# First attention: the queries' roots spread by DMA like the keys', all six query tiles placed during projected tiles 16 and 17

## The chip, the cores and the metric

The kernel runs on one core of one Trainium2 chip. The metric is device time in microseconds (us) of one execution; the kernel before was run three times, at 1268.03, 1268.10 and 1268.12 us, median 1268.1.

## The reference, cut to what matters

One inference step of a two-layer encoder, with 256 prompt rows and 64 sample rows (320 in all) of width 1024. Layer 0 is a half feed-forward, a differential attention of six heads beside an attention over a memory, and another half feed-forward; then come shared keys and values and a second layer. What matters here is the start of layer 0's attention, where queries and keys are normalised per head half of 64:

```python
def rms_norm(x, g):
    y = xf * lax.rsqrt(jnp.mean(xf * xf, axis=-1, keepdims=True) + EPS)
    return (y * g.astype(jnp.float32)).astype(x.dtype)
...
q, k, v, qm = jnp.split(hn @ p['w_in'], [SELF_WIDTH, 2 * SELF_WIDTH, 3 * SELF_WIDTH], axis=-1)
q = rms_norm(q.reshape(B, S, H_A, 2, HEAD_DIM), p['g_q'])
k = rms_norm(k.reshape(B, S, H_A, 2, HEAD_DIM), p['g_k'])
```

## The kernel before, in words

Everything is kept transposed: features on the 128 partitions, the 320 rows along the free axis. Each fp32 product is made of three matmuls on split operands (a high part and a rest): high weights with high input, high weights with the input's rest, the weights' rest with high input (lines 523 to 525). SyncE loads pairs of weight blocks (1 MB each) into `raw[0]` and `raw[1]`; ScalarE copies a block to its high part (`split_hi`, L1168), VectorE subtracts to get the rest (`split_lo`, L1609) and thereby releases TensorE (`lo_ready`) and SyncE's next load. Every engine has its program written out in order by hand, and engines meet only at semaphores.

The stage `pa` projects layer 0's input into 20 tiles of [128, 320]: tiles 0 to 5 are keys, 6 to 11 queries, 12 to 17 values, 18 and 19 the memory's queries. One pass of the loop on an engine is called j here, as in the code. Tile j uses slot (j // 2) % 2 of the weights, so tiles 12, 13 and 16, 17 use slot 0, and 14, 15 and 18, 19 slot 1. The blocks of tiles 14 and 15 are split by VectorE at its j = 11, those of tiles 16 and 17 at j = 13, those of tiles 18 and 19 at j = 15. TensorE writes tile j into one of four banks and may run up to four tiles ahead of VectorE, which drains each tile (L1713) and counts `acc_free`. VectorE's pass is: drain, then what the function `after_pa` adds, then the split, then a root if one is due.

For the norms, ScalarE and GpSimd square each tile, TensorE sums the squares into one row per head half (L549, L551), and ScalarE (Ln, Exp, Square, Identity) and VectorE (`head_root`, L1639) make of these sums 12 rows of inverse roots. To scale a tile, two of these rows have to be spread over 64 partitions each. There are two ways to do so:

- **By DMA** (`mkv0`, `mkv1`, `pa_k`, `kv`): ScalarE's queue writes the roots to a tensor in HBM (`rows_to_memory`, L1210) at its j = 9, and at j = 10 reads them back in two DMAs, each spreading over 64 partitions (`rows_from_memory`, L1219), into `early_rows`, which is the tile `pt`. VectorE then scales tiles in place (`head_scale`, L1654), once both DMAs have landed (`d_rows`). For the six keys it does so two at a time at j = 13, 14 and 15.
- **By matmul** (`pa_q`, `pa_m`, `pb_m`): VectorE also splits the roots into `rs` (L1648, L1649), and TensorE multiplies `rs` by a selecting matrix into an auxiliary bank, one matmul per tile (`head_broadcast`, L564). VectorE scales from that bank (`query_tile`, then `query_blocks`, L1661), two instructions for a tile, one for each half of the partitions, and writes the queries into the blocks of `qz`.

The roots of `pa_q` are made at ScalarE's j = 13 and VectorE's j = 14. TensorE spreads queries 0 and 1 after tile 16, 2 and 3 after tile 17, 4 after tile 19 and 5 in the attention's first unit; VectorE places them in the same order. Ahead of tile 19 TensorE waits until tile 17 is drained (L1050) and then issues the scores of the attention's unit 0 (L769 to L772) and two turns of values into the two auxiliary banks (L571); two more turns stand inside tile 19, at its input blocks k = 4 and k = 6 (`within_pa`), and each waits until VectorE or ScalarE has taken an earlier one (`take_slot`, L1668). VectorE's `maxima` of unit 0 (L1836) and these takes follow its drain of tile 18. After tile 19 the attention runs nine units.

Of the kernel before, what the change touches and what calls it, by code (L numbers as in the profile page):

```python
# [20 lines left out]
F32 = mybir.dt.float32  # L21
# [59 lines left out]

AUX0 = {"mkv0": 0}
AUX0["mkv1"] = AUX0["mkv0"] + 2
AUX0["pa_q"] = AUX0["mkv1"] + 2
AUX0["pa_v"] = AUX0["pa_q"] + 4
AUX0["pa_q4"] = AUX0["pa_v"] + 5
AUX0["pa_m"] = AUX0["pa_q4"] + 2
AUX0["kv"] = AUX0["pa_m"] + 2
AUX0["dec"] = AUX0["kv"] + 1 + 6 + 1


ROWS = {"mkv0": (0, 2, N_MEM), "mkv1": (1, 2, N_MEM), "pa_k": (2, 6, R), "kv": (3, 6, R)}
SCALED = {"mkv0": 0, "mkv1": 2, "pa_k": 4, "kv": 10}
AUX0["pb_m"] = AUX0["dec"] + 2

# [65 lines left out]
def encoder_kernel(nc, a):  # L161

    ctx = ExitStack()
    with ctx:
# [3 lines left out]
        def sem(name):  # L168
            return ctx.enter_context(nc.semaphore(name))
# [98 lines left out]
        lf8_hi = sb("lf8_hi", [P, 3 * H_B + P], F32R)  # L268
        lf8_lo = sb("lf8_lo", [P, 3 * H_B + P], F32R)
        zT = qk[0:H_B, 13, :]  # L270
        rows_out = nc.dram_tensor("rows_out", [4, 12, R], F32, kind="Internal").ap()
        scratch = nc.dram_tensor("bias_scratch", [64, H_A, NREL + 1], F32, kind="Internal").ap()

        banks = [ctx.enter_context(nc.psum_tensor(f"bank{i}", [P, 512], F32)) for i in range(6)]
# [25 lines left out]
        def row_tile(hn, j):  # L300
            n, tiles, w = ROWS[hn]
            return rows_of(hn)[:, j * w:(j + 1) * w]
# [94 lines left out]
        d_rows_out = sem("d_rows_out")  # L397
        d_rows = sem("d_rows")
        k_scaled = sem("k_scaled")

        const_loads = [(select, a["select"]), (late, a["late"]), (hot, a["hot"]), (table, a["table"]),
                       (lamv, a["lamv"])]
# [110 lines left out]
        def _(pe):  # L513
# [44 lines left out]
            def head_broadcast(hn, f0, w, tiles=None):  # L558

                idx, s_n, _ = HNORM[hn]  # L560
                pe.wait_ge(hr_ready, idx + 1)
                for n, j in enumerate(range(s_n) if tiles is None else tiles):
                    wait_aux(f0 + n)
                    mm(aux[(f0 + n) % 2][:, 0:w], pair_of(j), rs[:, 0:w], start=True, stop=True  # L564
                       ).then_inc(aux_ready, 1)
# [158 lines left out]
            def attention(layer):  # L724
# [132 lines left out]
                def between():  # L857

                    pe.wait_ge(pt_first, u0 + step[0] + 1)
                    pe.wait_ge(pt_second, u0 + step[0] + 1)  # L860
# [2 lines left out]

                def run_heads_first():
                    pe.wait_ge(acc_free, TILE0["pa"] + 20)
                    scores(1)
                    for i in range(len(units)):
                        step[0] = i
                        turns_of(i)
                        scores(i + 2)  # L870
                        if i == 0:
                            between()
                            head_broadcast("pa_q", AUX0["pa_q4"] + 1, R, [5])
                        if i in (2, 3):
                            between()
                            head_broadcast("pa_m", AUX0["pa_m"] + i - 2, R, [i - 2])
                        if i == 7:
                            head_stat("sub", 5, R)
                        values(i)
                        if i == 8:  # L880
                            sub_rows(range(4))
                        if i == 0:
                            head_stat("pa_m", 0, R)
                            head_stat("pa_m", 1, R)
                        if i == 2:
                            head_stat("sub", 0, R)
                        if 2 <= i <= 5:
                            head_stat("sub", i - 1, R)
# [134 lines left out]
            def left_mkv(d):  # L1023
# [8 lines left out]
                if d % 2 == 0:  # L1032
# [7 lines left out]
            ffn_out("out0", left_mkv)  # L1040


            aux_by = [[AUX0["pa_q4"] + 1] + [AUX0["pa_q4"] + 2] * 2 + [AUX0["pa_m"] + 1] + [AUX0["kv"]] * 5,
                      [AUX0["pb_m"] + 2] * 9]
            scores_a, attention_a, rows_a = attention(0)
            scores_b, attention_b, _ = attention(1)
# [1 line left out]
            def before_pa(j):  # L1048
                if j == 19:

                    pe.wait_ge(acc_free, TILE0["pa"] + 18)
                    pe.wait_ge(aux_free, AUX0["pa_q"] + 1)
                    pe.wait_ge(d_cache_a, 64)
                    scores_a(0)
                    turn_slot(AUX0["pa_v"], vT, [(v, 0, P, v * P) for v in range(4)])
                    turn_slot(AUX0["pa_v"] + 1, vT, [(v, P, P, v * P) for v in range(4)])
# [6 lines left out]
                    turn_slot(AUX0["pa_v"] + 3, vT, [(4 + v, c * P, P, (2 * c + v) * P) for c in range(2) for v in range(2)])  # L1063

            def after_pa(j):
                if 16 <= j < 18:
                    head_broadcast("pa_q", AUX0["pa_q"] + 2 * j - 32, R, [2 * j - 32, 2 * j - 31])
                if j == 19:
                    turn_slot(AUX0["pa_v"] + 4, vT, [(4 + v, 2 * P, 64, v * P) for v in range(2)])
                    head_broadcast("pa_q", AUX0["pa_q4"], R, [4])  # L1070

            projection("pa", R, [("pa_k", 0, 2), ("pa_q", 6, 2)], 20, after=after_pa, before=before_pa,
                       within=within_pa)
# [81 lines left out]
        def _(act):  # L1155
# [56 lines left out]
            def rows_from_memory(hn):  # L1212

                n, tiles, w = ROWS[hn]
                act.wait_ge(d_rows_out, 16 * (n + 1))
                for e in range(2):
                    src = bass.AP(rows_out.tensor, (12 * n + e) * R, [[0, HD], [2 * R, tiles], [1, w]])
                    dst = rows_of(hn)[HD * e:HD * e + HD, :]
                    act.dma_start(dst.rearrange("p (t r) -> p t r", t=tiles), src).then_inc(d_rows, 16)  # L1219
# [306 lines left out]
            def key_rows(hn):  # L1526
                def after(j):
                    if j == 9:
                        rows_to_memory(hn)
                    if j == 10:  # L1530
                        rows_from_memory(hn)
                return after

            def before_last(j):
# [59 lines left out]
        def _(dve):  # L1594
# [56 lines left out]
            def head_scale(hn, dst, g, tiles):  # L1651
                dve.wait_ge(d_rows, 32 * (ROWS[hn][0] + 1))
                for j in tiles:
                    stt(out=dst(j), in0=dst(j), scalar=g(j), in1=row_tile(hn, j), op0=ALU.mult, op1=ALU.mult  # L1654
                        ).then_inc(k_scaled, 1)
# [28 lines left out]
            def query_tile(f, src, t, name):  # L1684
                dve.wait_ge(aux_ready, f + 1)
                query_blocks(src, t, hgain(name), aux[f % 2])
# [127 lines left out]
            def attention(layer):  # L1814
# [96 lines left out]
                def run_heads_first():  # L1911
                    f = AUX0["pa_v"]
                    take_slot(f + 4, vrow[0:64, 2, 512:768], 64, 0, 256)
                    query_tile(AUX0["pa_q4"], qk[:, 4, :], 4, "qa")
                    maxima(1, 0)
                    maxima(1, 1)
                    for i in range(len(units)):
                        if i < 8:
                            copy_second(i)
                        invert(i + 1, 0)  # L1920
                        maxima(i + 2, 0)
                        invert(i + 1, 1, i in (6, 7))
                        if i == 0:
                            query_tile(AUX0["pa_q4"] + 1, qk[:, 5, :], 5, "qa")
                        if i in (2, 3):
                            query_tile(AUX0["pa_m"] + i - 2, qk[:, 10 + i, :], 4 + i, "qm0")
                        maxima(i + 2, 1)
                        if i == 7:
                            out_tile(7)
                            head_root("sub", R)  # L1930
                        if i != 7:
                            out_tile(i)
                        if i == 8:
                            sub_scale(range(6))
                            for t in (4, 5):
                                dve.wait_ge(sub_hi, t + 1)
                                tt(mixlo[:, t, :], out_tile_of(t), f32(mixhi[:, t, :]), ALU.subtract).then_inc(sub_rest, 1)
                        if i == 1:
                            head_root("pa_m", R)
                        if i in HALF_AT:  # L1940
                            split_half("wo0", HALF_AT[i])
                        if i == 8:
                            split_half("wo0", 2)
                            split_half("wo0", 3)
# [76 lines left out]
            def hgain(name):  # L2021
                return gain[:, HGAIN[name]:HGAIN[name] + 1]
# [50 lines left out]
            maxima_b, inverse_b, attention_b = attention(1)  # L2073

            def after_pa(j):
                if 13 <= j < 16:
                    head_scale("pa_k", lambda k: qk[:, 6 + k, :], lambda k: hgain("ka"), [2 * j - 26, 2 * j - 25])
                if 16 <= j < 18:
                    dve.wait_ge(zeroed, 1)
                    for q in (2 * j - 32, 2 * j - 31):  # L2080
                        query_tile(AUX0["pa_q"] + q, qk[:, q, :], q, "qa")
                if j == 18:
                    maxima_a()
                    for c in range(2):
                        take_slot(AUX0["pa_v"] + c, vrow[:, c, 0:512], P, 0, 512)
# [393 lines left out]
```

## Time and profile before

| what | value |
|---|---|
| median of three runs | 1268.1 us |
| the profiled execution's own time | 1268.2 us |
| its span | 1266.2 us |
| TensorE busy | 1256.4 us (99%) |
| VectorE busy | 748.7 us (59%) |
| ScalarE busy | 561.1 us (44%) |
| GpSimd busy | 187.4 us (15%) |

The span is that from the first to the last instruction of one profiled execution; its own time is 2.0 us longer. Matmuls are pipelined, so that one can begin before the last has ended: what counts for the path is the distance from one start to the next. PE is TensorE, DVE VectorE, ACT ScalarE, POOL GpSimd, SP SyncE.

### The profile page before, as it was taken

The page shows a single profiled execution, that of the slowest core. Times are in us where ns is not written, and L with a number is a line of the kernel's source. Part 1 is how long each engine was busy: PE and PEld are TensorE (multiplying, and loading weights), DVE is VectorE, ACT ScalarE, POOL GpSimd, SP SyncE. Part 2 cuts the span into 40 slices and gives each one's busy share as a digit, 9 for nine tenths or more (in the row PEclk, how much of TensorE's full clock was granted, in tenths as well). Part 3 has the DMA queues.
Part 4 walks back from the last instruction along what each step waited for, and adds up shares of the span by engine and source line. Part 5 has one row for each costly group of instructions (what it writes and reads, how often), then busy time and mean ns, then how long its engine had stood idle before and what let it go on. Part 6 is the DMA issues. An engine that isn't in the chain of part 4 may idle for free.

```text
span 1266.2 us, 22363 instructions
## 1 busy us (share of the span) xinstructions
PE 1256.4 (99%) x8756; PEld 1238.8 (98%) x8756; DVE 748.7 (59%) x1127; ACT 561.1 (44%) x829; POOL 187.4 (15%) x206
## 2 busy tenths in 40 slices
PE   9999999999999999999999999999999999999999
PEld 9999999999998999999999999999997899999999
DVE  7766575554777656564544775654456765556433
ACT  6543453344376543433353444333355754343322
POOL 0120021146143000000132000001134420000000
PEclk9999999999999999999999999999999999999999
DMA  8364445646214444454454534355440134444343
GB/s 307 136 180 136 166 144 162 209 168 196 102 35 162 139 162 137 161 179 142 139 176 144 198 134 165 133 166 164 157 166 34 69 133 167 138 160 136 134 141 129
DMA packets 41069, 190.17 MB, mean 150 GB/s; under 512 B 4592, under 2 KB 15248, under 8 KB 25904
## 3 DMA queue, kind: packets, MB, share of 16 engines
q1 hardware_dynamic: 37296, 183.43, 42.3%
q0 software_dynamic: 1184, 3.13, 1.2%
q10 hardware_dynamic: 2528, 2.77, 0.9%
q8 instruction: 42, 0.69, 0.2%
q14 instruction: 19, 0.16, 0.0%
HBM read 182.38 MB, written 6.94 MB: 150 GB/s over the span
## 4 chain that ended last, share of the span: by engine, by line
PE 98%; ACT 1%; DVE 1%; DMA 0%; issue 0%; SPq 0%; DVEq 0%; ACTq 0%
PE bank L523 30%; PE bank L525 30%; PE bank L524 30%; PE bank L937 1%; PE bank L760 1%; PE bank L799 1%; PE bank L802 1%; PE bank L769 1%; PE outs L549 0%; PE outs L836 0%; PE outs L551 0%; DMA x<-in_xT 0%; PE bank L571 0%; ACT ew L1349 0%; PE outs L533 0%
## 5 line engine op out<-in xcount | busy, mean ns | idle before, releaser
L523 PE MATMUL bank<-xhi,whi 128*128 128x320 f32 (+1 forms) x1760 | 545.6, 310 | 1.1 <-DVE wlo L1999 0.9
L525 PE MATMUL bank<-xhi,wlo 128*128 128x320 f32 (+1 forms) x1760 | 543.0, 309 | 0.0
L524 PE MATMUL bank<-xlo,whi 128*128 128x320 f32 (+1 forms) x1760 | 543.0, 309 | 0.0
L1609 DVE TENSOR_TENSOR wlo<-raw,whi 128x2048 fp32r<-128x2048 f32 (+1 forms) x176 | 361.6, 2054 | 236.8 <-ACT whi L1168 236.6
L1168 ACT ACTIVATE whi<-raw 128x2048 fp32r<-128x2048 f32 (+1 forms) x177 | 304.4, 1720 | 327.6 <-PE bank L525 321.9
L523 PEld LDWEIGHTS bank<-xhi,whi 128*128 128x128 f32 x1760 | 330.5, 188 | 3.6 <-issue 1.9
L524 PEld LDWEIGHTS bank<-xlo,whi 128*128 128x128 f32 x1760 | 330.6, 188 | 0.5
L525 PEld LDWEIGHTS bank<-xhi,wlo 128*128 128x128 f32 x1760 | 330.5, 188 | 0.0
L523 PE MATMUL bank<-hhi,whi 128*128 128x320 f32 x704 | 217.7, 309 | 0.0
L525 PE MATMUL bank<-hhi,wlo 128*128 128x320 f32 x704 | 217.5, 309 | 0.0
L524 PE MATMUL bank<-hlo,whi 128*128 128x320 f32 x704 | 217.5, 309 | 0.0
L524 PEld LDWEIGHTS bank<-hlo,whi 128*128 128x128 f32 x704 | 132.2, 188 | 0.0
L523 PEld LDWEIGHTS bank<-hhi,whi 128*128 128x128 f32 x704 | 132.2, 188 | 0.0
L525 PEld LDWEIGHTS bank<-hhi,wlo 128*128 128x128 f32 x704 | 132.1, 188 | 0.0
L1280 ACT ACTIVATE hhi<-hid 128x320 f32 (+1 forms) x88 | 40.8, 464 | 135.8 <-DVE hid L1746 135.8
L1272 ACT ACTIVATE silu<-gate 128x320 f32<-128x320 f32 x88 | 40.6, 463 | 107.4 <-DVE gate L1736 107.1
L1736 DVE TENSOR_TENSOR gate<-bank,r 128x320 f32<-128x320 f32 x88 | 42.3, 486 | 70.2 <-PE bank L525 69.9
L2203 POOL TENSOR_TENSOR ssum<-ssum,sq 128x320 f32<-128x320 f32 (+1 forms) x42 | 49.1, 1169 | 208.2 <-ACT sq L1311 172.2
L1752 DVE TENSOR_TENSOR hlo<-hid,hhi 128x320 f32 (+1 forms) x88 | 43.7, 497 | 30.0 <-ACT hhi L1280 30.0
L1743 DVE TENSOR_TENSOR up<-bank,r 128x320 f32<-128x320 f32 x88 | 42.8, 487 | 25.1 <-PE bank L525 25.1
L2218 POOL TENSOR_TENSOR hsq_lo<-hsq,hsq_hi 128x320 fp32r<-128x320 f32 (+1 forms) x38 | 52.7, 1386 | 17.9 <-ACT hsq_hi L1225 16.2
L1777 DVE SCALAR_TENSOR_TENSOR x<-bank,x 128x320 f32 (+1 forms) x32 | 15.7, 492 | 60.1 <-PE bank L525 60.1
(237 smaller groups left out, 1040.1 us busy)
## 6 DMA issues: line engine op xcount, KB each, us to landing
raw<-in_w_ffn_in SPq DMA_DIRECT2D x85, 1024.0 KB, 4.8
raw<-in_w_ffn_out SPq DMA_DIRECT2D x64, 704.0 KB, 4.1
raw<-in_w_in_a SPq DMA_DIRECT2D x10, 1024.0 KB, 4.8
raw<-in_w_out SPq DMA_DIRECT2D x8, 1024.0 KB, 4.8
raw<-in_w_kv SPq DMA_DIRECT2D x6, 1024.0 KB, 4.8
raw<-in_w_mkv SPq DMA_DIRECT2D x4, 1024.0 KB, 4.7
raw<-in_w_in_b SPq DMA_DIRECT2D x4, 1024.0 KB, 4.8
raw<-in_w_ffn_in SPq DMA_DIRECT2D x6, 256.0 KB, 6.3
```

What stands on the lines that cost most here:

```text
L523: mm(acc, wh, mhi(ks[q]), start=start and q == 0, stop=False)
L524: mm(acc, wh, mlo(ks[q]), start=False, stop=False)
L525: last = mm(acc, wl, mhi(ks[q]), start=False, stop=stop and q == nk - 1)
L1168: nc.scalar.activation(whi[slot][:, 0:size], raw[slot][:, 0:size], ACT.Copy).then_inc(hi_ready[slot], 1)
L1272: nc.scalar.activation(silu[:, c, :], gate[:, c, :], ACT.Silu).then_inc(silu_out, 1)
L1280: nc.scalar.activation(hhi[:, bass.ds(2 * i + c, 1), :], hid[:, c:c + 1, :], ACT.Copy).then_inc(hh_ready, 1)
L1609: tt(wlo[slot][:, 0:size], raw[slot][:, 0:size], f32(whi[slot][:, 0:size]), ALU.subtract).then_inc(lo_ready[slot], 1)
L1736: tt(gate[:, c, :], banks[4 + c if spare else c][:, 0:R], r[:], ALU.mult).then_inc(acc_free, 1)
L1743: tt(up[:, c, :], banks[2 + c][:, 0:R], r[:], ALU.mult).then_inc(acc_free, 1)
L1752: tt(hlo[:, bass.ds(2 * i + c, 1), :], hid[:, c:c + 1, :], f32(hhi[:, bass.ds(2 * i + c, 1), :]), ALU.subtract).then_inc(hl_ready, 1)
L2203: nc.gpsimd.tensor_tensor(ssum[:, 0:w], ssum[:, 0:w], sq[:, k % 2, 0:w], ALU.add).then_inc(ssum_step, 1)
L2218: nc.gpsimd.tensor_tensor(hsq_lo[:, s % 2, 0:w], hsq[:, 0:w], hsq_hi[:, s % 2, 0:w].bitcast(F32), ALU.subtract).then_inc(hlo_ready, 1)
```

## The change

The query roots get a place of their own among the rows that go through memory (index 3; `kv` moves to 4), and the semaphore `q_scaled` counts placed query tiles. ScalarE writes the query roots to memory at j = 14 and reads them back at j = 15, into the same tile `pt`, after all six keys have been scaled. For that, the keys are scaled three at a time at VectorE's j = 11 and 12, and no longer at 13 to 15. The six query tiles are placed three at a time at j = 16 and 17. All six `head_broadcast` matmuls of `pa_q` go away, with the auxiliary slots that they used. VectorE's root of `pa_q` then takes the branch for rows, without the split into `rs`.

```diff
-ROWS = {"mkv0": (0, 2, N_MEM), "mkv1": (1, 2, N_MEM), "pa_k": (2, 6, R), "kv": (3, 6, R)}
+ROWS = {"mkv0": (0, 2, N_MEM), "mkv1": (1, 2, N_MEM), "pa_k": (2, 6, R), "pa_q": (3, 6, R), "kv": (4, 6, R)}
...
                 def run_heads_first():
                     pe.wait_ge(acc_free, TILE0["pa"] + 20)
+                    pe.wait_ge(q_scaled, 6)
                     scores(1)
...
-                        if i == 0:
-                            between()
-                            head_broadcast("pa_q", AUX0["pa_q4"] + 1, R, [5])
...
                     pe.wait_ge(acc_free, TILE0["pa"] + 18)
-                    pe.wait_ge(aux_free, AUX0["pa_q"] + 1)
+                    pe.wait_ge(q_scaled, 1)
...
             def after_pa(j):
-                if 16 <= j < 18:
-                    head_broadcast("pa_q", AUX0["pa_q"] + 2 * j - 32, R, [2 * j - 32, 2 * j - 31])
                 if j == 19:
                     turn_slot(AUX0["pa_v"] + 4, vT, [(4 + v, 2 * P, 64, v * P) for v in range(2)])
-                    head_broadcast("pa_q", AUX0["pa_q4"], R, [4])
...
                 act.wait_ge(d_rows_out, 16 * (n + 1))
+                if hn == "pa_q":
+                    act.wait_ge(k_scaled, SCALED["pa_k"] + 6)
...
+                    if hn == "pa_k" and j == 14:
+                        rows_to_memory("pa_q")
+                    if hn == "pa_k" and j == 15:
+                        rows_from_memory("pa_q")
...
                     take_slot(f + 4, vrow[0:64, 2, 512:768], 64, 0, 256)
-                    query_tile(AUX0["pa_q4"], qk[:, 4, :], 4, "qa")
...
-                        if i == 0:
-                            query_tile(AUX0["pa_q4"] + 1, qk[:, 5, :], 5, "qa")
...
             def after_pa(j):
-                if 13 <= j < 16:
-                    head_scale("pa_k", lambda k: qk[:, 6 + k, :], lambda k: hgain("ka"), [2 * j - 26, 2 * j - 25])
+                if 11 <= j < 13:
+                    head_scale("pa_k", lambda k: qk[:, 6 + k, :], lambda k: hgain("ka"), range(3 * j - 33, 3 * j - 30))
                 if 16 <= j < 18:
                     dve.wait_ge(zeroed, 1)
-                    for q in (2 * j - 32, 2 * j - 31):
-                        query_tile(AUX0["pa_q"] + q, qk[:, q, :], q, "qa")
+                    dve.wait_ge(d_rows, 32 * (ROWS["pa_q"][0] + 1))
+                    for q in range(3 * j - 48, 3 * j - 45):
+                        query_blocks(qk[:, q, :], q, hgain("qa"), row_tile("pa_q", q), q_scaled)
```

## Rows read from the trace of the kernel before

**Rows 1.** The page: span, and the chain that ended last by engine.
```profile
span 1266.2 us, 22363 instructions
...
PE 98%; ACT 1%; DVE 1%; DMA 0%; issue 0%; SPq 0%; DVEq 0%; ACTq 0%
```

**Rows 2.** Windows: busy us of PE, PEld, DVE, ACT, POOL; clock; DMA share; GB/s.
```profile
269.50:337.60 68.10, 68.10 (x465) 67.94 (x464) 40.55 (x53) 26.90 (x34) 33.20 (x25) 1.00 0.52 173
...
350.40:355.00 4.60, 4.60 (x38) 4.55 (x38) 2.88 (x12) 3.10 (x13) 1.12 (x2) 1.00 0.00 0
```

**Rows 3.** Timeline around the spreading matmuls (L564): start, us, engine, line, what.
```profile
330.02 0.46 PE L564 MATMUL bank<-rs,select 128*128 128x320 f32 x2
330.32 0.31 PE L523 MATMUL bank<-xhi,whi 128*128 128x320 f32 x1
...
344.70 0.49 DVE L1713 TENSOR_TENSOR qk<-bank,r 128x320 f32<-128x320 f32 x1
344.74 0.39 PE L564 MATMUL bank<-rs,select 128*128 128x320 f32 x1
345.25 1.47 PE L769 MATMUL bank<-qk,qz 128*128 128x64 f32 x8
...
350.36 0.40 PE L564 MATMUL bank<-rs,select 128*128 128x320 f32 x1
350.59 0.59 PE L840 MATMUL outs<-pt,vrow 128*128 128x256 f32 x2
```

**Rows 4.** One tile: the reads of the spread roots into pt, issue and landing.
```profile
L1219 ACTq DMA_DIRECT2D pt<-rows_out x2: 581/612/643, 308.9 to 309.5; - x2
...
DMA to landing us min/median/max: 6.9/7.6/8.3
```

**Rows 5.** Timeline of DVE, its passes j = 9 to 19 (see text).
```profile
301.62 0.48 DVE L1645 SCALAR_TENSOR_TENSOR rt<-rt 64x320 f32<-64x320 f32 x1
...
313.76 2.29 DVE L1609 TENSOR_TENSOR wlo<-raw,whi 128x2048 fp32r<-128x2048 f32 x1 [1.51 <-ACT whi L1168]
...
319.38 0.49 DVE L1713 TENSOR_TENSOR vT<-bank,r 128x320 f32<-128x320 f32 x1 [2.92 <-PE bank L525]
319.78 1.00 DVE L1654 SCALAR_TENSOR_TENSOR qk<-qk,early,pt 128x320 f32<-128x320 f32 x2
...
331.32 2.24 DVE L1661 SCALAR_TENSOR_TENSOR qz<-qk,early,bank 64x320 f32<-64x320 f32 x4
...
340.06 1.28 DVE L1668 COPY vrow<-bank 128x512 f32<-128x512 f32 x2
...
346.57 0.22 DVE L1836 CUSTOM_DVE_ANT_0 ew<-bank,bias 128x64 f32<-128x64 f32 x1
...
347.83 0.08 DVE L1836 DVE_READ_ACCUMULATOR2_ANT nb<- 128x1 f32 x1
```

**Rows 6.** Timeline of PE: first product of tile 14, first score, turn at k = 4.
```profile
319.46 0.30 PE L523 MATMUL bank<-xhi,whi 128*128 128x320 f32 x1
...
337.64 1.36 PE L769 MATMUL bank<-qk,qz 128*128 128x64 f32 x8
...
341.87 0.60 PE L571 MATMUL bank<-early,vT 128*64 128x128 f32 x4
```

**Rows 7.** One tile: rows_out, its writes and the reads for kv; landing of those reads.
```profile
L1210 ACTq DMA_DIRECT2D rows_out<-rt x4: 263/303/527, 187.6 to 685.9; - x4
L1219 ACTq DMA_DIRECT2D late_rows<-rows_out x2: 616/720/824, 687.8 to 688.5; - x2
...
DMA to landing us min/median/max: 5.1/5.8/6.6
```

**Rows 8.** DMA by queue, stretches 310:312 (first line) and 312:314: packets, MB, share.
```profile
q1 hardware_dynamic: 90, 0.74, 92.3%
...
q10 hardware_dynamic: 244, 0.31, 54.6%
```

**Rows 9.** Waits of PE, the longest group: waiter, releaser, us in total, times, longest us.
```profile
PE outs L829 <- ACT pt L1359: 2.5, 2, 1.3
```

More of the change, by code:

```diff
@@ L83 @@
 AUX0["mkv1"] = AUX0["mkv0"] + 2
[L84 to L87, printed above, removed]
+AUX0["pa_v"] = AUX0["mkv1"] + 2
+AUX0["pa_m"] = AUX0["pa_v"] + 5
 AUX0["kv"] = AUX0["pa_m"] + 2
 AUX0["dec"] = AUX0["kv"] + 1 + 6 + 1
-ROWS = {"mkv0": (0, 2, N_MEM), "mkv1": (1, 2, N_MEM), "pa_k": (2, 6, R), "kv": (3, 6, R)}
+ROWS = {"mkv0": (0, 2, N_MEM), "mkv1": (1, 2, N_MEM), "pa_k": (2, 6, R), "pa_q": (3, 6, R), "kv": (4, 6, R)}
 SCALED = {"mkv0": 0, "mkv1": 2, "pa_k": 4, "kv": 10}
@@ L270, in encoder_kernel @@
         zT = qk[0:H_B, 13, :]
-        rows_out = nc.dram_tensor("rows_out", [4, 12, R], F32, kind="Internal").ap()
+        rows_out = nc.dram_tensor("rows_out", [5, 12, R], F32, kind="Internal").ap()
         scratch = nc.dram_tensor("bias_scratch", [64, H_A, NREL + 1], F32, kind="Internal").ap()
@@ L399, in encoder_kernel @@
         k_scaled = sem("k_scaled")
+        q_scaled = sem("q_scaled")
         const_loads = [(select, a["select"]), (late, a["late"]), (hot, a["hot"]), (table, a["table"]),
@@ L1040, in _ @@
             ffn_out("out0", left_mkv)
-            aux_by = [[AUX0["pa_q4"] + 1] + [AUX0["pa_q4"] + 2] * 2 + [AUX0["pa_m"] + 1] + [AUX0["kv"]] * 5,
+            aux_by = [[AUX0["pa_m"]] * 3 + [AUX0["pa_m"] + 1] + [AUX0["kv"]] * 5,
                       [AUX0["pb_m"] + 2] * 9]
```

## The prediction

> **What bounds the kernel now.** I read the page first. The chain that ended last is 98% TensorE in a span of 1266.2 us [rows 1]: whatever keeps TensorE waiting is paid in full, and work of the others costs nothing until TensorE waits for it. The windows say the same of the two stretches touched: TensorE is busy for all 68.10 us of the projection up to the scores, and for all 4.60 us of a stretch inside the attention, while VectorE is busy 40.55 of 68.10 us and 2.88 of 4.60 us [rows 2]. The list of waits shows where TensorE does stand: the longest group is 2.5 us in two waits [rows 9], at the ends of the attentions, for work that starts only when TensorE's last scores are out. So there are two questions: how much TensorE work goes away, and whether anything is made so late that TensorE newly waits. For the second I followed VectorE's timeline pass by pass, and the DMAs of the roots from issue to landing. In those rows look at the order: a drain, then keys or queries, and only then the split of the weights.
>
> The profiled execution took 1268.2 us, 2.0 us above its span and 0.1 us above the median of 1268.1. All terms below are differences within that execution, and I add them to the median. About 0.2%, or 2.5 us, is what a measurement of this kernel can tell from no change.
>
> **What is removed.** Six spreading matmuls. Four stand between tiles: the pair at 330.02 ends in the next product at 330.32 [rows 3], 0.30 us, and there is one more such pair, so 0.6 us. The fifth, at 344.74, lies beside the drain of tile 19, which lasts from 344.70 to 345.19, and the scores that wait for it start at 345.25 [rows 3]: it gives nothing. The sixth takes 350.36 to 350.59, 0.2 us [rows 3]. Together 0.8 us. Six placed queries become no cheaper: the nearest price is the same line's, four instructions in 2.24 us, 0.55 each [rows 5], so 3.3 for three tiles. Only where the scale is read from changes. The lower bound is the pace of the keys' scaling, which reads `pt`: 1.00 us for two, which at the 0.54 of one is 0.46 apart [rows 5], so 2.8 for three tiles. I take 3.3, as shape and partitions are the same. VectorE saves two operations of the root's split, some 1.0 us, and ScalarE's two writes and reads are only issues; neither is on the path.
>
> **First wait: the keys, three at j = 11.** The keys' roots are read back in two DMAs, issued at 308.9 and 309.5, which land 6.9 and 8.3 us later, the second at 317.8 [rows 4]. Nothing ahead of them changes. Before, VectorE asked for them at 319.8 and found them there [rows 5]. Now it asks after draining tile 11, at about 312.2, and stands until 317.8. Behind that wait in VectorE's order stands the split of the blocks of tiles 14 and 15, which before ran at 313.76 [rows 5], as soon as ScalarE's part was done. Now it comes after three keys (3 x 0.46 = 1.4): from 319.2 to 321.5 with its 2.29. TensorE starts tile 14 only then, plus the 0.06 that it needed after the drain at 345.19 [rows 3]: at 321.6 instead of 319.46 [rows 6]. **TensorE loses 2.1 us.** The bound of four tiles doesn't help, since TensorE lacks weights, not a bank.
>
> After that VectorE drains tile 12 (0.40 from one start to the next [rows 5]), scales the other three keys (1.4), drains tile 13 (0.40) and splits for tiles 16 and 17 from 323.6 to 325.9. TensorE, with 3.52 for a tile (24 products at half the 0.30 of the pair), reaches tile 16 at 328.7, so this split costs nothing. SyncE's next weight loads, queued behind these splits, are for the stage after and have time.
>
> **Second wait: the query roots.** VectorE drains tile 14 from 325.8 and makes the root in two operations of some 0.5 each (at j = 8 the second ran from 301.62 to 302.10 [rows 5]): 325.8 + 0.4 + 1.0 = 327.2. ScalarE has been standing at j = 14 for this; behind it are only its split at j = 15, not due before 328.9, and the read. The write goes out at 327.2. In `kv` the same write went out at 685.9 and its reads at 687.8 [rows 7], so I take 1.9: the reads go out at 329.1. From the first issue to the second landing the same two reads took 8.9 us for the keys (308.9 to 317.8) [rows 4], behind a weight load that had the DMA engines to itself until 312 [rows 8], and 7.3 for `kv` (687.8 to 688.5 + 6.6) [rows 7]. Here the load of the output weights, issued after the split that ends at 325.9, is nearly through at 329.1, so I take 7.5, near `kv`: landed at **336.6**. The bounds are 336.2 (ready when tile 15 ends, 7.3) and 338.0 (8.9).
>
> From there VectorE is the chain, and I follow it to the point in tile 19 (k = 4) at which TensorE's third turn needs a bank that VectorE must first empty; before, TensorE passed it at 341.87 without waiting [rows 6]. VectorE: three queries 3.3, drain of tile 17 0.4, three queries 3.3, drain of tile 18 0.4, the five maxima of unit 0 1.35 (346.57 to 347.91), the first take 0.65 (half of 1.28) [rows 5], some 0.1 for the two hand-overs: 9.5 in all, so 346.1. TensorE alone would be there at 341.87 + 2.1 - 0.6 = 343.4. It waits twice: ahead of the scores for the drain of tile 17 (340.4 against 339.2), and at k = 4 for the rest. The second wait is thus **2.7 us** over the first. The queue behind TensorE is everything, so it all counts. With the sixth matmul's 0.2 after that:
>
> 2.1 - 0.6 + 2.7 - 0.2 = **+4.0 us**, so 1268.1 + 4.0 = 1272.1 us.
>
> By the bounds: landing at 336.2 and queries at 2.8 give 344.7 at k = 4, +2.6; landing at 338.0 and 3.35 give 347.6, +5.5. This case runs from 1270.7 to 1273.6. New waits on `q_scaled` cost nothing, since the tiles are placed before tile 18's drain, which the takes wait for anyhow. GpSimd adds no work, and its queue is not passed.
>
> **Where a rule speaks otherwise.** The Trainium skill, "DMA: Bandwidth & Descriptors", section "Anatomy of one DMA — SWDGE (gpsimd) path", gives a DMA a fixed 2.0 us plus its bytes at 436 GB/s; by that, an estimate, two reads of 480 KB would land some 4.3 us after issue, the first wait and the second would vanish, and the sum would be -0.8. The trace disagrees, with 8.9 and 7.3 us for the pair.
>
> **Rivals.**
> - *Only the first wait.* The query roots come in time, and TensorE pays 2.1 - 0.8 = +1.3: 1269.4 us. It needs k = 4 to be ready by 343.4, so a landing by 333.9, or by 334.9 at 2.8 for three tiles: under 6 us after an issue at 329.1. For it: the first of the two reads took 5.1 in `kv` [rows 7]. Against: VectorE waits for both, and 7.3 is the least seen.
> - *No wait at all*, not slower: the reads of the keys land by 315.4 (319.46 less 2.29, 1.4 and the hand-over), so that tile 14's weights are in time, and those of the queries likewise. Then only the matmuls count, 1267.3 us. Against: the landing at 317.8 [rows 4] has nothing ahead of it that changes. By the Trainium skill's "DMA: Bandwidth & Descriptors", in the section named above, the reads would be as early as this.
> - *The attention is held by VectorE.* Two placed queries, 2.2 us, leave it [rows 5]; if TensorE waited on them there, and neither new wait reached it, -3.0: 1265.1 us. Against: TensorE is busy throughout the attention's stretch and VectorE is not [rows 2].
> - *Worse than reckoned.* The reads of the queries run into the next weight load as well and land beyond 338.0, at a us for each us: 1274 us or more. The traffic ahead of the keys' reads [rows 8] shows that loads can hold them up.
>
> **How the numbers follow.** The forecast has 0.76, of which 0.04 lies under 2.5 us; only the first wait 0.13; no wait 0.04; VectorE in the attention 0.02; worse 0.05. So slower 0.77, same 0.21, faster 0.02. The range goes from the first rival's 1269.4 to a little above the forecast's own end, 1274.0, and leaves out the rest.
>
> **What would show it.** In the changed kernel's timeline VectorE idles from about 312 to 317.8 for a DMA, the first product of tile 14 stands at 321.6, L564 has four instructions instead of ten, the second read lands near 336.6, and TensorE has gaps ahead of the first score and at k = 4. I am wrong if tile 14 starts at 319.5 (the first wait doesn't bind), if the reads land before 334 (the second doesn't), if the placements run much faster than 0.55 each, or if the clock falls in the gap of 2.1 us, which is longer than any wait of 1.3 that the rows show [rows 9].

## The result, and the profile after

Six runs of the changed kernel took 1274.34 to 1275.88 us, median 1274.63; six runs of the kernel before beside them 1268.03 to 1268.70, median 1268.18. That is 1.0052 times as long (95% interval 1.0041 to 1.0062), 6.45 us. The forecast was 1272.1 with a range up to 1274.0. The sign came as foretold; the size was missed by 2.5 us.

The profiled execution took 1274.46 us, its span 1272.5 against 1266.2 [rows 1]. The page of the changed kernel, span and chain:

```profile
span 1272.5 us, 22349 instructions
...
PE 94%; DVE 2%; DMA 2%; ACT 1%; issue 0%; SPq 0%; ACTq 0%; DVEq 0%
```

TensorE has given up four hundredths of the chain, and VectorE and the DMAs now stand in it. Its waits (waiter, releaser, us in total, times, longest) say where:

```profile
PE outs L828 <- ACT pt L1355: 2.5, 2, 1.3
PE bank L522 <- DVE wlo L1609: 2.0, 1, 2.0
...
PE bank L570 <- DVE vrow L1668: 1.2, 1, 1.2
PE bank L768 <- DVE vT L1713: 1.1, 1, 1.1
```

The first line is that of [rows 9]. The other three are new, and they are the three that the prediction named: tile 14's weights, the turn at k = 4, and the first scores behind the drain of tile 17. The timeline of VectorE (start, us, line, what, idle time before it) shows both causes:

```profile
312.15 0.49 DVE L1713 TENSOR_TENSOR qk<-bank,r 128x320 f32<-128x320 f32 x1 [2.94 <-PE bank L524]
318.34 1.48 DVE L1654 SCALAR_TENSOR_TENSOR qk<-qk,early,pt 128x320 f32<-128x320 f32 x3 [5.70 <-DMA pt<-rows_out]
319.74 2.28 DVE L1609 TENSOR_TENSOR wlo<-raw,whi 128x2048 fp32r<-128x2048 f32 x1
...
328.33 0.49 DVE L1645 SCALAR_TENSOR_TENSOR rt<-rt 64x320 f32<-64x320 f32 x1
...
338.58 3.39 DVE L1661 SCALAR_TENSOR_TENSOR qz<-qk,early,pt 64x320 f32<-64x320 f32 x6 [2.94 <-DMA pt<-rows_out]
342.00 0.49 DVE L1713 TENSOR_TENSOR vT<-bank,r 128x320 f32<-128x320 f32 x1
342.41 3.38 DVE L1661 SCALAR_TENSOR_TENSOR qz<-qk,early,pt 64x320 f32<-64x320 f32 x6
```

In [rows 5] the split of tiles 14 and 15 ran at 313.76; now it runs at 319.74, behind a wait of 5.70 us for the keys' roots and three keys. The queries' roots arrive at 338.5 where 336.6 was foretold, and two blocks of 3.4 us follow. ScalarE's timeline has the transfer itself, and the tile `pt` (from 318 to 345) its landing, 4.8 us after the first read's issue and 6.4 after the second's:

```profile
328.85 0.30 ACTq L1204 DMA_DIRECT2D rows_out<-rt  x1
330.99 1.92 ACT L1162 ACTIVATE whi<-raw 128x2048 fp32r<-128x2048 f32 x1 [7.48 <-PE bank L524]
331.50 1.26 ACTq L1215 DMA_DIRECT2D pt<-rows_out  x2
```

```profile
DMA to landing us min/median/max: 4.8/5.6/6.4
```

TensorE's timeline where [rows 6] had 319.46 and 341.87 without a wait:

```profile
322.07 0.64 PE L522 MATMUL bank<-xhi,whi 128*128 128x320 f32 x1 [2.05 <-DVE wlo L1609]
322.51 0.47 PE L523 MATMUL bank<-xlo,whi 128*128 128x320 f32 x1
322.77 0.47 PE L524 MATMUL bank<-xhi,wlo 128*128 128x320 f32 x1
...
325.44 0.32 PE L522 MATMUL bank<-xhi,whi 128*128 128x320 f32 x1
325.60 0.31 PE L523 MATMUL bank<-xlo,whi 128*128 128x320 f32 x1
325.75 0.31 PE L524 MATMUL bank<-xhi,wlo 128*128 128x320 f32 x1
...
348.23 0.63 PE L570 MATMUL bank<-early,vT 128*64 128x128 f32 x4 [1.17 <-DVE vrow L1668]
```

Look at the distances, not only at the gap. From 322.51 to 325.17 products start 0.26 to 0.27 us apart, and from 325.60 on 0.15 apart. The windows (busy us and counts of PE, PEld, DVE, ACT, POOL; granted clock; DMA share; GB/s) name the reason, a granted clock of 0.50, the 1.2 GHz level:

```profile
322.00:325.40 3.40, 3.33 (x12) 3.33 (x13) 3.40 (x7) 1.45 (x4) 0.00 (x0) 0.50 0.62 190
325.40:328.00 2.60, 2.60 (x19) 2.60 (x19) 1.59 (x3) 0.00 (x0) 0.00 (x0) 0.99 0.62 199
```

**A ledger from a fixed point.** Executions differ by some tenths before the change touches anything: tile 12's first product stands at 311.85 us before and at 312.25 after. So I count from there. All figures in us; the last column is the distance to the span's end less that of before (954.3).

| kernel | tile 14 starts | roots written | read back | second read landed | turn at k = 4 | end, over before |
|---|---|---|---|---|---|---|
| before | 7.6 | - | - | - | 30.0 | 0 |
| forecast | 9.75 | 15.35 | 17.25 | 24.75 | 34.25 | +4.0 |
| after | 9.8 | 16.6 | 19.25 | 26.2 | 36.0 | +5.9 |
| after, again (e11) | 10.0 | 16.8 | 20.2 | 27.2 | 37.0 | +6.8 |
| e3, gap filled | 10.1 | 15.8 | 19.6 | 26.5 | 36.5 | +6.4 |
| e9, load held back | 9.8 | 16.6 | 18.8 | 25.9 | 35.7 | +5.5 |
| e10, both | 10.0 | 15.65 | 17.5 | 24.4 | 34.1 | +4.0 |

The first column is as foretold. The loss begins at the roots: written 1.25 us late (tile 14 took 5.14 us instead of 3.52, at the low clock), and then 2.65 us instead of 1.9 from write to read. Those 2.65 us are not the write's alone: ScalarE comes to the reads only behind its own split, and this one waited for TensorE until 330.99, that is 18.75 in the table's count; the write held the reads for the rest, up to 19.25 (e9 below shows the split's part by itself). Tile 14's delay is not added to the end by itself, since VectorE is the chain by then; what counts is how late the roots land.

### The profile page after: what moved, and what is told of

The parts are those of the page before. It is cut to its first block, busy times and chain, and to the rows that moved or that the text cites. A ratio compares the mean times of both kernels' runs of the same rounds, so it can differ in the third digit from the quotient of the medians.

```text
span 1272.5 us, 22349 instructions
## 1 busy us (share of the span) xinstructions
PE 1257.5 (99%) x8750; PEld 1239.2 (97%) x8750; DVE 747.8 (59%) x1125; ACT 561.1 (44%) x829; POOL 185.5 (15%) x206
## 4 chain that ended last, share of the span: by engine, by line
PE 94%; DVE 2%; DMA 2%; ACT 1%; issue 0%; SPq 0%; ACTq 0%; DVEq 0%
PE bank L522 29%; PE bank L524 29%; PE bank L523 29%; DMA pt<-rows_out 1%; PE bank L934 1%; PE bank L798 1%; PE bank L759 1%; PE bank L801 1%; PE bank L768 1%; DVE qz L1661 0%; DMA raw<-in_w_ffn_in 0%; ACT ew L1345 0%; PE outs L548 0%; DVE wlo L1609 0%; PE outs L550 0%
## 5 line engine op out<-in xcount | busy, mean ns | idle before, releaser
L522 PEld LDWEIGHTS bank<-xhi,whi 128*128 128x128 f32 x1760 | 331.2, 188 | 6.6 <-DVE wlo L1609 2.3
L523 PEld LDWEIGHTS bank<-xlo,whi 128*128 128x128 f32 x1760 | 331.1, 188 | 0.5
```

The source lines that it names most:

```text
L522: mm(acc, wh, mhi(ks[q]), start=start and q == 0, stop=False)
L523: mm(acc, wh, mlo(ks[q]), start=False, stop=False)
```

## The experiments

The theory: the two waits are what costs, and the missing two us come from the low clock behind the first gap. The rival that grew on the way: the roots' write is late for a reason of its own. Each time is beside runs of the kernel before on the same chip.

**e1: the first wait alone.** The kernel before, with the keys scaled at j = 11 and 12.

```diff
-                if 13 <= j < 16:
-                    head_scale("pa_k", lambda k: qk[:, 6 + k, :], lambda k: hgain("ka"), [2 * j - 26, 2 * j - 25])
+                if 11 <= j < 13:
+                    head_scale("pa_k", lambda k: qk[:, 6 + k, :], lambda k: hgain("ka"), range(3 * j - 33, 3 * j - 30))
```

> The kernel before with one part of the change alone: the keys scaled three at a time at VectorE's j = 11 and 12. Theory (the first wait costs its gap and, in the trace of the changed kernel, twelve products at about half pace behind it): VectorE stands until some 317.8 us for the keys' roots, tile 14 starts about 2.2 us late, the clock drops behind the gap for some 1.6 us, total +3.8 us, about 1272.0 us. Rival (the slow products belong to something else of the change, the gap alone counts): +2.2 us, about 1270.4 us, no slow products behind tile 14's start. Rival (the first wait is absorbed later): within 1 us of before.

Measured: 1272.09, 1.0029 (1.0017 to 1.0041), 3.5 us. In the profiled execution TensorE waits 2.2 us ahead of tile 14 and loses 2.5 to the end. Its windows are no copy of those of after:

```profile
320.00:322.00 2.00, 0.41 (x3) 0.15 (x1) 2.00 (x2) 1.79 (x1) 0.00 (x0) 1.00 0.00 0
322.00:324.00 2.00, 1.34 (x9) 1.35 (x10) 2.00 (x5) 1.84 (x5) 0.00 (x0) 1.00 0.15 33
```

The gap is there, the clock stays at 1.00, and products go on 0.15 us apart. So the first wait costs about what was foretold, and the low clock does not follow such a gap each time. The six runs fit that: the three with a mean granted clock of 1.000 took 1271.28 to 1271.78, the three with 0.999 took 1272.40 to 1273.96. A mean clock does not say where it fell, though, and 2 of the 17 runs of the kernel before beside them have 0.999 too (1270.34 and 1270.47 us).

**e8: e1 a second time**, for the clock.

> The kernel of e1 again, for one more profile. Theory (after a gap of about 2.2 us the granted clock falls in some executions and not in others): either of two profiles, +2.5 us with tile 14 at full pace, as in e1, or about +4.1 us with twelve slow products behind the gap, as in the changed kernel. Rival (the clock falls only with something that the rest of the change brings): +2.5 us and full pace again.

Measured: 1270.85 us; a wait of 2.3 us, tile 14 at 10.1, +2.6 at the end, clock at full. Same reading as e1.

**e2: the first wait taken away.** The changed kernel, with the split for the next tiles ahead of the keys at j = 11 and 12.

```diff
+                    if stage == "pa" and 11 <= j < 13:
+                        head_scale("pa_k", lambda k: qk[:, 6 + k, :], lambda k: hgain("ka"), range(3 * j - 33, 3 * j - 30))
...
-                if 11 <= j < 13:
-                    head_scale("pa_k", lambda k: qk[:, 6 + k, :], lambda k: hgain("ka"), range(3 * j - 33, 3 * j - 30))
```

> The changed kernel with one order turned round: at VectorE's j = 11 and 12 the split of the weights comes before the keys, so the first wait holds up no weights; everything about the queries stays as changed. Theory (two separate waits): tile 14 starts without a gap at about 319.5 us, the slow products are gone, and the second wait remains: roots landed at 334.5 to 336.0, the turn at k = 4 of tile 19 at 344.0 to 345.5 against 341.3 of TensorE's own, so +1.9 to +3.4 us over before, about 1270.9 us. Rival (the second wait was made by the delay of the first): about -0.8 us, 1267.4 us.

Measured: 1272.92, 1.0034 (1.0022 to 1.0046), 4.3 us, more than I had thought. Tile 14 starts at 7.6 as before, so this wait is gone. But TensorE now stands 3.1 us ahead of the first scores, and the clock falls behind that gap. Waits and windows of e2:

```profile
PE bank L768 <- DVE vT L1713: 3.1, 1, 3.1
```

```profile
341.00:343.00 2.00, 2.00 (x10) 1.82 (x10) 1.91 (x5) 0.00 (x0) 0.00 (x0) 0.60 0.03 8
343.00:345.00 2.00, 2.00 (x13) 2.00 (x13) 1.95 (x8) 0.47 (x1) 0.42 (x1) 0.55 0.00 0
```

The roots were written at 325.76, a good three us earlier than in after, and read back only at 329.63: 3.9 us later, though ScalarE's split ahead of the reads was no hindrance here (it began at 327.13):

```profile
325.76 0.30 ACTq L1204 DMA_DIRECT2D rows_out<-rt  x1
...
329.63 1.26 ACTq L1215 DMA_DIRECT2D pt<-rows_out  x2
```

The DMA view of 325.8 to 328.7 says why. Ahead of its list of issues it has the queues (packets, MB, share of 16 engines; a share adds up the times of the packets and can pass 100%), and there is one only:

```profile
q1 hardware_dynamic: 119, 0.97, 86.1%
issues: line engine op xcount, KB each, median us to landing
rows_out<-rt ACTq DMA_DIRECT2D x1, 15.0 KB
```

The write of 15 KB was issued in this stretch, yet its queue, q10, moves nothing. q1 is SyncE's load of 1 MB of output weights. q10's 24 packets pass between 328.7 and 329.2, when that load is through. So the rival has a mechanism: **the write waits until the load is through.**

**e3: the gap filled.** The changed kernel, with 13 products that nobody reads ahead of tile 14, in the time in which TensorE stands.

```diff
+                    if stage == "pa" and j == 14:
+                        for _ in range(13):
+                            mm(aux[0][:, 0:R], pair_of(0), xhi[:, 0, :], start=True, stop=True)
```

> The changed kernel plus 13 matmuls of no use into a free auxiliary bank, ahead of TensorE's wait for the weights of tile 14 (about 1.9 us of work in a gap of 2.2). They add work and take no wait away. Theory (the clock falls because TensorE stands idle in the gap): the granted clock stays at full, tile 14 runs at 0.147 us a product from its start, and all that follows comes 1.6 us earlier, about 1273.0 us. Rival (the slow products have another cause): same time as the changed kernel, about 1274.6 us, products still slow. Rival (added work simply adds): 1276 us or more.

Measured: 1275.28, 1.0056 (1.0042 to 1.0070). Tile 14 goes at full clock (windows 322 to 324 and 324 to 326 at 1.00), and nothing is gained; the theory of the clock alone falls. (The changed kernel's own runs agree: one of the six has a mean clock of 1.000 and took 1274.55 us, the others below 1.000 took 1274.34 to 1275.88.) The ledger shows the place: the roots are written 0.8 us earlier than in after and read back 0.35 later, since the write meets the load from its start (packets of the load from 327.7 to 331.2, write issued at 327.9). The wait ahead of the scores grows to 2.6, and this time the clock falls there (0.73 and 0.50 in 343 to 345 and 345 to 347).

**e6: e2 with the load held back.** SyncE waits until the roots have been read before it loads the output weights.

```diff
             load_stage("pa", 3)
+            sp.wait_ge(d_rows, 32 * (ROWS["pa_q"][0] + 1))
             load_stage("wo0")
```

> As e2, and SyncE holds back the first load of the output weights until the query roots have landed. Theory (the 15 KB write of the roots waited behind that 1 MB load: issued at 325.8, it moved only at 328.8, when the load was through): the write lands some 1.4 us after issue, the reads go out at about 327.2 instead of 329.6 and land at about 334.2 instead of 336.7; the gap ahead of the scores shrinks from 3.1 to about 1.0 us, the clock stays at full, and the kernel stands about +1.8 us over before instead of the +4.4 of e2. Rival (the write is slow by itself, the load was a coincidence): reads out at 329 or later, +4.4 us as e2.

Measured: 1270.10, 1.0016 (1.0006 to 1.0025). DMA view of 325.6 to 327.0, and ScalarE's timeline:

```profile
q10 hardware_dynamic: 24, 0.02, 4.8%
```

```profile
325.64 0.30 ACTq L1205 DMA_DIRECT2D rows_out<-rt  x1
326.88 1.92 ACT L1163 ACTIVATE whi<-raw 128x2048 fp32r<-128x2048 f32 x1 [3.62 <-PE bank L525]
327.05 1.26 ACTq L1216 DMA_DIRECT2D pt<-rows_out  x2
```

Without the load the same write takes 1.4 us up to the reads, not 3.9, and the roots land 2.5 us earlier than in e2 (21.9 from tile 12 against 24.4). TensorE's gaps are 0.6 and 1.2, its clock stays at 1.00, and +4.4 at the end becomes +1.6.

**e9: after with the load held back**, and **e10: that and the gap filled.** The two edits of e6 and e3 on the changed kernel. If the two causes are the whole of what the forecast left out, e10 must give its sum.

> The changed kernel, and SyncE holds back the first load of the output weights until the query roots have landed; nothing else. Theory (the roots land late for two reasons that overlap: the write behind that load, and the drop of the clock behind the first gap, which delays tiles 14 and 15): with the first reason alone removed, the write lands 1.4 us after issue, the reads go out when tile 15 ends, some 0.5 us earlier than in the changed kernel, and the kernel stands about +5.2 us over before. Rival (the load is the whole cause): +4.0 us. Rival (the clock is the whole cause): +5.9 us, as the changed kernel.

> The changed kernel with both: the load held back as in e9, and 13 matmuls of no use in the first gap as in e3. Theory (both reasons together make up all that the forecast missed): no slow products behind tile 14's start, the reads out about 17.5 us after the start of tile 12 and landed at about 24.4, the gap ahead of the scores under 1 us, and the kernel stands +4.0 us over before, which is the forecast's sum. Rival (a third cause is left): +5 us or more.

Measured, e9: 1273.29, 1.0033 (1.0021 to 1.0046), 4.8 us; e10: 1272.33, 1.0030 (1.0019 to 1.0041), 3.85 us. e9's profiled execution has the low clock (0.50 in 324 to 326), writes late and ends at +5.5. Its write is through the DMA engines by 329.4, but ScalarE comes to the reads at 330.54, behind a split of its own that waits until 330.46 for TensorE's late tiles:

```profile
330.46 1.92 ACT L1163 ACTIVATE whi<-raw 128x2048 fp32r<-128x2048 f32 x1 [7.45 <-PE bank L525]
330.54 1.26 ACTq L1216 DMA_DIRECT2D pt<-rows_out  x2
```

So the low clock alone puts the reads at 18.8, 1.55 us behind the forecast. The median of e9 mixes both clocks: four of its six runs have a mean of 1.000 (1272.38 to 1273.85 us), two are below (1273.62 and 1273.70). e10 has neither cause, and all its eight runs have 1.000: waits, landing and DMA view of 328.3 to 328.7,

```profile
PE bank L571 <- DVE vrow L1672: 1.2, 1, 1.2
PE bank L772 <- DVE vT L1717: 0.6, 1, 0.6
...
PE bank L523 <- DVE wlo L1613: 0.3, 1, 0.3
```

```profile
DMA to landing us min/median/max: 4.8/5.5/6.3
```

```profile
q10 hardware_dynamic: 24, 0.02, 16.6%
```

and each step of its row in the ledger stands within 0.4 us of the forecast's: read back at 17.5 for 17.25, landed at 24.4 for 24.75, k = 4 at 34.1 for 34.25, +4.0 for +4.0. That the sum comes out so exactly is in part luck, since these small misses cancel. The wait for tile 14 is hardly smaller there: useless products fill 2.1 us of it.

**e11: the changed kernel once more.** No edit.

> The changed kernel again, for one more profile. Theory (the fall of the clock comes in some executions behind the first gap; where it does not, TensorE is earlier at the second gap, which is then longer): either slow products behind tile 14's start, or a gap of 2.5 us or more ahead of the scores; +5.6 to +6.5 us from the start of tile 12 either way. Rival (the first profile was an odd one): no slow products in either place and +4.5 us or less.

Measured: 1274.88 us. The clock falls behind the first gap again (0.50 in 322 to 324), it is 3.4 us from the write to the reads, and the wait ahead of the scores is 1.9. The clock does not fall behind that one.

**e4, e5, e7, e12: the placements spread out.** Starting from e2: the six queries one by one between VectorE's other work, the last ones inside the attention, TensorE's `q_scaled` waits at 2, 3, 5 and 6. e5 moves queries 3, 4 and 5 one place forward each; e7 is e5 with SyncE's hold of e6; e12 is e7 again. The core of e4 and the step to e5:

```diff
-                    pe.wait_ge(q_scaled, 6)
+                    pe.wait_ge(q_scaled, 2)
...
+                    place(3)
                     maxima(1, 0)
                     maxima(1, 1)
-                    place(3)
+                    place(4)
...
-                        if i < 2:
-                            place(4 + i)
+                        if i == 0:
+                            place(5)
```

> A version meant to have neither wait: as in e2 the splits come before the keys, and the queries are placed where VectorE has time, query 0 after the drain of tile 17, query 1 after the takes of the first two turns, query 2 ahead of tile 19's last copy, query 3 after the maxima of unit 1, queries 4 and 5 in the attention's first two units. Theory (only order costs, the DMA way itself is free once its landing is behind other work): TensorE loses the six spreading matmuls and no gap over 0.3 us appears, -0.8 to -0.3 us, about 1267.5 us. Rival (the landing of the query roots, some 336 us, is too late for the scores however the queries are ordered): +0.5 to +2 us.

Measured, e4: 1269.93, 1.0010 (1.0001 to 1.0019). It was 0.3 us ahead up to the attention's second unit, and lost it at one wait, 1.4 us for L563 behind L1894: query 5, placed at 355.90 inside the second unit, pushed the root of `pa_m` and a copy behind it, for which TensorE stands.

> As e4, with queries 3, 4 and 5 placed otherwise: 3 ahead of the maxima of unit 1, 4 behind them, 5 in the attention's first unit, none in its second. Theory (the 1.4 us that e4 lost in the attention came from the placement in the second unit, which pushed VectorE's root of the memory queries and the copy behind it): that wait goes away, and the kernel stands 0.3 us below before, as e4 did ahead of it. Rival (VectorE has no room for two placements more in the attention, wherever they stand): +1 us or more, with another wait of TensorE.

Measured, e5: 1268.65, 1.0002 (0.9993 to 1.0011). That wait is gone; +0.3 at the end.

> As e5, and SyncE holds back the first load of the output weights as in e6. Theory: query 0 is placed before TensorE wants the scores, no new wait is left, and only the removed matmuls count: -0.8 us against before. Rival (the load held back is missed later, by the output projection): a wait of TensorE for those weights, +1 us or more.

> The kernel of e7 again, for more runs beside the kernel before. Theory (only the removed matmuls count): -0.4 to -0.8 us against before. Rival (what e7 showed was chance): within 0.2 us of before.

Measured, e7: 1267.89 beside 1268.38, 0.9997 (0.9988 to 1.0006); e12: 1268.22 beside 1268.48, 0.9999 (0.9990 to 1.0008). Both profiled executions pass k = 4 and the second scores 0.6 us earlier than before, the four broadcasts, and end 0.3 earlier (954.0 from tile 12). This keeps the idea without its waits, but no measurement tells it from the kernel before: the whole prize was some tenths.

## Why the prediction was right or wrong

**Right: what bounds the kernel.** Where TensorE stands, the time is paid. Broadcasts: L563, which was L564, has four instructions left of ten, and e7 shows 0.6 us for the four between tiles. The sixth gave nothing that shows in e7: TensorE is 0.6 ahead at the second scores and 0.3 at the end, and where the sixth stood it has a new wait of 0.16 us for ScalarE (L840 behind L1362).

**Right: the first wait.** 2.2 us for the foretold 2.1 (tile 14 at 9.8 against 7.6), by the mechanism named: roots of the keys landing at 318.3 with 9.1 us from first issue, three keys, split, 0.05 of hand-over. e1 has it alone and e2 without it. So no wait at all, and the attention held by VectorE with no new wait reaching TensorE, fall as rivals; only the first wait falls by the 1.1 and 1.2 us for which TensorE stands again later. (By its own terms the rival no wait at all needed the keys' reads by 315.7, not 315.4; they came at 318.3.)

**Right: the placements.** 3.39 and 3.38 for three tiles against 3.3. From the landing to k = 4 it took 9.75 us, against 9.5. The 1.35 us for unit 0's maxima in that sum was read from rows that are unit 1's (346.57 to 347.91); unit 0's took 1.25 here.

**The step that failed: the time at which the roots are read back.** The prediction took from `kv` 1.9 us between write and read, and put the reads at 329.1, 17.25 from tile 12. They went out at 19.25 and 20.2 in two executions. Two things went into that, and e10, which takes both away, brings the sum back to +4.0:

- *The load.* The prediction did look at the load of the output weights, for the reads, but not for the write, and it took that load to be nearly through at 329.1. The page of before has the time of such a load from issue to landing,

```profile
raw<-in_w_out SPq DMA_DIRECT2D x8, 1024.0 KB, 4.8
```

so that one issued at 325.9 lands at 330.7 and covers the write from its issue at 327.2 on. [rows 8] had the rest: the keys' reads, issued at 308.9 and 309.5, moved nothing from 310 to 312, while q1 loaded. With the load in its way the write took 2.65 to 3.9 us to the reads (after, e11, e3, e2); without it 1.4 (e6). The row of `kv` was itself no price of a write alone: in its 1.9 us, 685.9 to 687.8, the DMA view of before shows 0.47 MB of another load,

```profile
q1 hardware_dynamic: 73, 0.47, 58.4%
q10 hardware_dynamic: 24, 0.02, 2.5%
```

and q10's 24 packets move only from 687.0 to 687.4, as that load ends. Its 1.9 held the rest of a load, and another load has another rest.
- *The clock.* It fell behind the first gap in after, e9 and e11. The prediction listed this as what would make it wrong and put no price on it: in its sum the term stands at nothing. It makes tile 14 take 1.6 us longer and, through its drain, the write of the roots 0.8 to 0.95 later (16.6 in after and e9; 15.8 and 15.65 in e3 and e10, where it is kept). It also holds ScalarE's split ahead of the reads (330.46 in e9, 329.30 in e10).

They don't add up, as e3 and e9 show: if only the clock is kept, the earlier write waits longer for the same end of the load; if only the load is held, the write still goes out 1.2 us later than forecast and ScalarE's split lets the reads go only at 18.8. By the runs' times, over before: 6.45 and 6.4 us with both (after, e11), 4.8 without the load (e9), 3.85 without either (e10).

Read along TensorE, from start to start, the way to k = 4 is 2.2 us (tile 14 later) + 1.6 (tile 14 at the low clock) - 0.6 (four broadcasts) + 1.3 + 1.45 (the two later waits) = 5.95 us, as the table has it (36.0 against 30.0). The last two make 2.75, near the 2.7 that the prediction had for them, but this is luck: the roots had VectorE ready 1.75 us later than foretold, and the low clock had TensorE later by about as much.

**Too small: the rival "worse than reckoned".** It had 0.05. Its landing beyond 338.0 and its 1274 us came, but not its mechanism: it had the reads run into a load, and it was the write that did, beside the low clock. The reads themselves, once issued, were faster than the forecast's 7.5: 7.0 in after (331.50 to 332.1 + 6.4) and 6.9 in e10, where nothing else moved beside them. The 4.3 us that the prediction worked out from a page of the Trainium skill ("DMA: Bandwidth & Descriptors", "Anatomy of one DMA — SWDGE (gpsimd) path") are seen nowhere here; that section is about DMAs which GpSimd issues, and these reads are issued by ScalarE, so for them the measurement decides.

**Open:** why the clock fell behind gaps of 2.05 (after), 2.2 (e11), 2.0 (e9), 2.6 (e3) and 3.1 us (e2) and stayed at full behind 2.2 and 2.3 in e1 and e8 and behind 1.9 in e11, and why the small write moves only after the load. Both were seen, neither was explained.

## What to carry to other kernels

When a step of a transfer through memory is moved, place its write as well as its reads against the big loads of the other queues: a price from another stage holds only if the DMA engines carried the same beside it. A new wait of TensorE costs its length and, in some executions, the low clock behind it (1.6 us for tile 14 here); give that case a price in the sum. And before a few matmuls are saved with new waits, set the prize (0.6 us here) against the way of the data that must now be in time (8.2 us here from the issue of the write to the landing of the second read with nothing in the way, as in e6).

## What was not expected of the hardware

- **A small write behind a big load.** 15 KB on ScalarE's queue, issued beside 1 MB on SyncE's, moved nothing for 1.8 us in after and about 3 in e2 and e3, until the load was nearly or wholly through. With the load held back its first packets came some 0.75 us behind the issue (e6, e9, e10). DMA view of after, 328.9 to 330.6 and then 330.6 to 331.1:

```profile
q1 hardware_dynamic: 92, 0.75, 104.5%
```

```profile
q10 hardware_dynamic: 24, 0.02, 9.6%
q1 hardware_dynamic: 17, 0.01, 5.7%
```

The Trainium skill, "DMA: Bandwidth & Descriptors", section "Queues, rings and completion order", says that each DMA engine takes turns between the queues with work, a packet at a time. By that rule the write would have moved among the load's packets; here it did not, and the measurement decides.

- **The low clock behind some gaps and not behind others of like length.** Ahead of tile 14, gaps of 2.0 to 2.2 us were followed by the low clock in the profiled executions of after, e9 and e11, and gaps of 2.2 and 2.3 us in e1 and e8 were not. The Trainium skill, "TensorE: Matmul & The Clock Gate", "Part 1: The HAM clock gate", says that one kernel's count of slow products, counted from its start, varies from run to run; the runs of e1, whose mean clocks are 1.000 and 0.999 with about 1.4 us between the means of their times, fit that, but do not show where in the kernel the clock fell.
